# Two-layer transformer block on one core: four modulation pieces of the first layer ahead of its projection, eight inside its attention, and the bias table moved from the start to the feed-forward

### What does this kernel compute?

```python
m_lat = silu(c) @ w_mod[l] + b_mod[l]        # six vectors of 1024 for the latent rows
m_ctx = silu(c_ctx) @ w_mod[l] + b_mod[l]    # and for the context rows
sh1, sc1, ga1, sh2, sc2, ga2 = split(m_lat, 6)          # likewise for the context
h = rmsnorm(x, norm1_g[l]) * (1 + sc1) + sh1            # 512 rows
q, k, v, u, g = split(h @ w_in[l])                      # 1024 -> 1792
attn = softmax(rope(norm(q)) @ rope(norm(k)).T) @ v     # 8 heads, 2 key/value heads
gm = gelu(u) * (w_spatial @ groupnorm(gelu(g)) + b_s)
x = x + ga1 * (concat(attn, gm) @ w_out[l])
h = rmsnorm(x, norm2_g[l]) * (1 + sc2) + sh2
x = x + ga2 * (relu(h @ w_ff1[l]) ** 2 @ w_ff2[l])
```

### What does the change do?

1. The SyncE stream carries four pieces of `w_mod`, then the four chunks of `w_in`, then the other eight pieces.
2. The statistics, norms and transposes of the first layer's rows run between the second and third piece; the transposed rows are copied to `hT` unscaled. Once shift 1 and scale 1 are known, DVE (k below 5) and ACT (k from 5) scale and shift `hT` in place.
3. The eight other pieces run on TensorE inside attention, one for every four units; the transposed probabilities use two PSUM banks instead of three, and the third goes to the pieces.
4. The columns of shift 2 and scale 2, and the eight gate matmuls, come after the spatial product.
5. The one-hot matrix is loaded and the bias table formed and written during the second group of the first layer's feed-forward; ACT waits for the write at the start of the second layer.

```diff
+FIRST_MODS = 4
+REL_STEP = 4
+DVE_SHARE = 5
...
+        def deferred(n, after, layer):
+
+            e, due = divmod(n - after, 4)
+            return e if layer == 0 and due == 0 and 0 <= e < 12 - FIRST_MODS else None
...
# SyncE
-            for c in range(12):
+            for c in range(FIRST_MODS):
...
+                if layer == 0:
+                    for c in range(FIRST_MODS, 12):
+                        mod_chunk(0, c)
# GpSimd
-            load(onehot, A["onehot"], consts_in)
...
+                if layer:
+
+                    pool.wait_ge(h_ready, 2)
+                    load(onehot, A["onehot"], onehot_in)
+                    pool.wait_ge(emptied["rel"], 1)
+                    load(bias_rows, spread(brow, 1, P), bias_out)
+                pool.wait_ge(emptied["msum"], 24 if layer else FIRST_MODS)
...
-                if layer == 0:
-
-                    pool.wait_ge(emptied["rel"], 1)
-                    load(bias_rows, spread(brow, 1, P), bias_out)
# TensorE
-            for c in range(12):
-                modulation(c % 4)
-                if c:
-                    modulation_sum(c - 1, 4 + (c - 1) % 4)
-            modulation_sum(11, 7)
...
+            modulation(0)
+            modulation(1)
+            modulation_sum(0, 4)
+            norm_T(("xTv", "xTs"), lambda t: xn[:, t % 2, :], xn_ready, TILES)
+            modulation(2)
+            modulation_sum(1, 5)
+            modulation(3)
+            modulation_sum(2, 6)
+            modulation_sum(3, 7)
...
+                if layer == 0:
+                    pe.wait_ge(emptied["msum"], FIRST_MODS)
+                    columns_of(0, (0, 1), 0)
+                    pe.wait_ge(h1_ready, 2)
...
+                PTB = 3 if layer else 2
...
+                    if deferred(n, 2, layer) is not None:
+                        modulation(5)
+                    if deferred(n, 4, layer) is not None:
+                        modulation_sum(FIRST_MODS + deferred(n, 4, layer), 5)
...
+                if layer == 0:
+                    pe.wait_ge(emptied["msum"], 12)
+                    columns_of(0, (3, 4), 4)
+                    gates_of(0)
...
+                        if layer == 0 and g == 1 and step == REL_STEP:
+                            pe.wait_ge(onehot_in, 16)
+                            pe.wait_ge(*me.freed(7))
+                            fill("rel", nc.tensor.matmul(me.claim("rel", 7)[0:DH, 0:REL], rel[:, :], onehot,
+                                                         start=True, stop=True))
# ScalarE
+            act.wait_ge(modA_ready, 1)
+            for k in range(DVE_SHARE, KD):
+                for v in range(2):
+                    one = hT[:, k, v * SEQ:(v + 1) * SEQ]
+                    last = nc.scalar.activation(one, one, ACT.Identity, bias=modcol[:, 0, k, v:v + 1],
+                                                scale=modA[:, 0, k, v:v + 1])
+            last.then_inc(h1_ready, 1)
...
-                if layer == 0:
+                if layer:
+                    gates_out()
                     act.wait_ge(bias_out, 16)
-                norm_evac(0, TILES)
+                    norm_evac(0, TILES)
...
+                    if deferred(n, 4, layer) is not None:
+                        partials(FIRST_MODS + deferred(n, 4, layer), 5)
...
+                if layer == 0:
+                    gates_out()
# VectorE
+            row_stats(TILES)
+            for t in range(2):
+                row_norm(t, xn[:, t, :]).then_inc(xn_ready, 1)
+            dve.wait_ge(bmod_in, 16 * 12)
+            modulation(0, 0, 4)
+            for t in range(TILES):
+                dve.wait_ge(filled["xTv"], me.next("xTv"))
+                free("xTv", v.tensor_copy(hT[:, 0:4, t * P:(t + 1) * P],
+                                          bank[2 * t][:, :].rearrange("p (a n) -> p a n", a=4)))
+                if t + 2 < TILES:
+                    dve.wait_ge(filled["xTs"], t + 1)
+                    row_norm(t + 2, xn[:, t % 2, :]).then_inc(xn_ready, 1)
+            for c in range(1, FIRST_MODS):
+                modulation(0, c, 4 + c)
+            columns_in(0, (0, 1), 0)
+            dve.wait_ge(emptied["xTs"], TILES)
+            for k in range(DVE_SHARE):
+                for u in range(2):
+                    one = hT[:, k, u * SEQ:(u + 1) * SEQ]
+                    last = v.tensor_scalar(one, one, modA[:, 0, k, u:u + 1], modcol[:, 0, k, u:u + 1], ALU.mult, ALU.add)
+            last.then_inc(h1_ready, 1)
...
+                    if deferred(n, 6, layer) is not None:
+                        c = FIRST_MODS + deferred(n, 6, layer)
+                        modulation(0, c, 5)
...
+                if layer == 0:
+                    modulation(0, 11, 5)
...
+                if layer == 0:
+                    columns_in(0, (3, 4), 4)
```

More of the change, by code:

```diff
@@ L36 @@
 NE = NK * NK
-VECTORS, CONSTS = 8, 9
+VECTORS, CONSTS = 8, 8
 CHUNKS_A, CHUNKS_B = 84, 18
+FIRST_MODS = 4
+REL_STEP = 4
+DVE_SHARE = 5
 STEPS = [(0, 0)] + [s for c in range(1, 8) for s in ((0, c), (1, c - 1))] + [(1, 7)]
@@ L159, in build, with modt @@
         bias_rows = nc.dram_tensor("bias_rows", [DH, P, REL], F32).ap()
-        modrow = [kT[:, 0, :], kT[:, 1, :], wsT[:, :, :].rearrange("p g n -> p (g n)")]
-        bmod = [wide[:, 0:CH], wide[:, CH:2 * CH], ggain[:, :]]
-        modt = xn[:, :, CH:2 * CH]
+        modrow = [[kT[:, 0, :], xn[:, 0, 0:CH], xn[:, 1, 0:CH]],
+                  [kT[:, 0, :], kT[:, 1, :], wsT[:, :, :].rearrange("p g n -> p (g n)")]]
+        bmod = [[wide[:, 0:CH], gate[:, 1, 0, 0:CH], gate[:, 1, 0, CH:2 * CH]],
+                [wide[:, 0:CH], wide[:, CH:2 * CH], ggain[:, :]]]
+        modt_first = big[:, 0:2 * CH].rearrange("p (a n) -> p a n", a=2)
+        def modt(n):
+            return modt_first[:, n % 2, :] if n < FIRST_MODS else xn[:, n % 2, CH:2 * CH]
         z = big[:, 0:3072].rearrange("p (t n) -> p t n", t=TILES)
@@ L244, in build @@
         bias_out, bias_in, final_in = sem("bias_out"), sem("bias_in"), sem("final_in")
+        onehot_in, h1_ready = sem("onehot_in"), sem("h1_ready")
         cond_zero, modA_ready = sem("cond_zero"), sem("modA_ready")
@@ L317, in build, with shifts @@
         COLUMN = {0: 0, 1: 1, 3: 2, 4: 3}
-        SHIFTS = [[(kind, half) for kind in COLUMN for half in range(2) if (2 * kind + half) % 4 == g] for g in range(4)]
+        def shifts(g, kinds):
+            return [(kind, half) for kind in kinds for half in range(2) if (2 * kind + half) % 4 == g]
+        def deferred(n, after, layer):
+            e, due = divmod(n - after, 4)
+            return e if layer == 0 and due == 0 and 0 <= e < 12 - FIRST_MODS else None
         def heads_after(c, t, n):
@@ L444, in _ @@
                     q = 32 * (c % 4)
-                    load(bmod[c // 4][q:q + 2, :], A["b_mod"][layer:layer + 1, c * CH:(c + 1) * CH].broadcast_to([2, CH]),
+                    load(bmod[layer][c // 4][q:q + 2, :], A["b_mod"][layer:layer + 1, c * CH:(c + 1) * CH].broadcast_to([2, CH]),
                          bmod_in)
-                pool.wait_ge(emptied["msum"], me.at(12 * (layer + 1), "msum"))
+                if layer:
[4 more added lines that the diff above has]
+                pool.wait_ge(emptied["msum"], 24 if layer else FIRST_MODS)
                 for a in range(AH + AKV):
@@ L596, in modulation_sum, with columns_of @@
                 o = me.claim("msum", b)
-                fill("msum", nc.tensor.matmul(o[q:q + 32, :], fold[:, :], modt[:, n % 2, :], start=True, stop=True))
-            for c in range(12):
-                modulation(c % 4)
-                if c:
-                    modulation_sum(c - 1, 4 + (c - 1) % 4)
-            modulation_sum(11, 7)
[L605 to L612, removed]
+                fill("msum", nc.tensor.matmul(o[q:q + 32, :], fold[:, :], modt(n), start=True, stop=True))
+            def columns_of(layer, kinds, b):
                 for g in range(4):
                     q = 32 * g
-                    pe.wait_ge(*me.freed(1 + g))
-                    o = me.claim("modT", 1 + g)
-                    for n, (kind, half) in enumerate(SHIFTS[g]):
+                    pe.wait_ge(*me.freed(b + g))
+                    o = me.claim("modT", b + g)
+                    for n, (kind, half) in enumerate(shifts(g, kinds)):
                         c = 2 * kind + half
@@ L621, in _ @@
                             last = nc.tensor.matmul(o[:, 8 * n + 2 * i:8 * n + 2 * i + 2],
-                                                    modrow[c // 4][q:q + 2, i * P:(i + 1) * P], eye[q:q + 2, q:q + 2],
-                                                    start=True, stop=True)
+                                                    modrow[layer][c // 4][q:q + 2, i * P:(i + 1) * P],
+                                                    eye[q:q + 2, q:q + 2], start=True, stop=True)
                             if g == n == i == 0:
@@ L626, in _, with gates_of @@
                     fill("modT", last)
+            def gates_of(layer):
```

(85 more changed lines are left out.)

### What did one profiled run look like?

The page is one execution under the profiler, slowest core; times in us unless marked ns, Lnnn a source line. Parts: engine busy times, 40 slices in busy tenths (PEclk is TensorE's granted clock), DMA queues, the critical chain, the costliest instruction groups (busy, mean ns, idle before and its releaser), DMA issues.

```text
span 3452.1 us, 30589 instructions
## 1 busy us (share of the span) xinstructions
PE 2388.3 (69%) x9831; PEld 1555.6 (45%) x9831; DVE 1767.5 (51%) x3784; ACT 704.7 (20%) x1334; POOL 1118.7 (32%) x1103
## 2 busy tenths in 40 slices
PE   5599799998989899865443335559987543334555
PEld 1356577996569767652211112227766221111222
DVE  1134456764456521256667766442124667776654
ACT  1123233332323226011111001112501111000111
POOL 1000000000000000036666667750002666676665
PEclk9798899999889999987766677779999776667777
DMA  9320278643224432359989999972233999999997
GB/s 369 65 89 2 83 291 264 221 179 108 73 108 186 165 122 98 122 195 346 341 334 334 348 343 345 350 288 98 99 122 140 339 337 341 337 356 345 345 332 285
DMA packets 263140, 797.54 MB, mean 231 GB/s; under 512 B 20793, under 2 KB 23065, under 8 KB 262976
## 3 DMA queue, kind: packets, MB, share of 16 engines
q0 software_dynamic: 151264, 542.69, 43.1%
q1 hardware_dynamic: 110736, 250.62, 19.9%
q10 hardware_dynamic: 976, 2.22, 0.2%
HBM read 793.60 MB, written 1.84 MB: 230 GB/s over the span
## 4 chain that ended last, share of the span: by engine, by line
PE 54%; DVE 22%; POOL 8%; issue 8%; DMA 5%; DVEq 1%; ACT 1%; ACTq 0%; POOLq 0%; SPq 0%
PE bank L564 23%; PE bank L768 8%; POOL big L503 8%; PE bank L981 8%; PE bank L785 8%; DVE hT L1711 7%; DVE xn L1711 7%; DMA ring<-in_w_mod 2%; DMA big<-in_expert_u,picks 2%; DVEq L1239 1%; PE bank L690 1%; DMA big<-in_expert_v,picks 1%; PE bank L584 1%; DVE ring L1654 1%; DVE xn L1266 1%
## 5 line engine op out<-in xcount | busy, mean ns | idle before, releaser
L981 PE MATMUL bank<-big,hT 128*128 128x512 f32 x1536 | 697.4, 617 | 854.1 <-ACT hT L1228 854.1
L981 PEld LDWEIGHTS bank<-big,hT 128*128 128x128 f32 x1536 | 303.5, 199 | 1248.0 <-ACT hT L1228 875.6
L503 POOL DMA_INDIRECT big<-in_expert_u,picks x512 | 548.6, 1072 | 825.4 <-DVE picks L1698 617.3
L503 POOL DMA_INDIRECT big<-in_expert_v,picks x512 | 528.1, 1032 | 316.6 <-issue 147.6
L564 PE MATMUL bank<-hT,ring 128*128 128x256 f32 x1792 | 406.2, 385 | 6.9 <-ACT hT L1137 3.1
L1743 DVE SCALAR_TENSOR_TENSOR xn<-big,dots,xn 128x1024 f32<-128x1024 f32 x128 | 165.2, 1291 | 478.4 <-DMA big<-in_expert_v,picks 474.0
L564 PEld LDWEIGHTS bank<-hT,ring 128*128 128x128 f32 x1792 | 341.0, 193 | 54.3 <-issue 8.7
L1711 DVE CUSTOM_DVE_ANT_0 xn<-big,gate 128x1024 f32<-128x1024 f32 x256 | 313.8, 1226 | 88.4 <-DMA big<-in_expert_u,picks 58.3
L1711 DVE CUSTOM_DVE_ANT_0 hT<-big,gate 128x1024 f32<-128x1024 f32 x256 | 313.0, 1223 | 21.2 <-DMA big<-in_expert_u,picks 14.2
L564 PE MATMUL bank<-ring,hT 128*128 128x512 f32 (+1 forms) x736 | 293.5, 559 | 36.6 <-issue 33.2
L1476 DVE TENSOR_TENSOR w_lo<-ring,w_hi 128x1024 fp32r<-128x1024 f32 x192 | 233.7, 1222 | 144.7 <-ACT w_hi L1129 143.6
(11 more groups left out here) (244 smaller groups left out, 2753.1 us busy)
## 6 DMA issues: line engine op xcount, KB each, us to landing
ring<-in_w_ff SPq DMA_DIRECT2D x48, 2048.0 KB, 7.5
ring<-in_w_in SPq DMA_DIRECT2D x26, 2048.0 KB, 9.1
ring<-in_w_mod SPq DMA_DIRECT2D x24, 2048.0 KB, 12.8
ring<-in_w_out SPq DMA_DIRECT2D x8, 2048.0 KB, 7.8
ring<-in_w_query SPq DMA_DIRECT2D x8, 2048.0 KB, 11.8
big<-in_expert_u,picks POOLq DMA_INDIRECT x512, 6.3
big<-in_expert_v,picks POOLq DMA_INDIRECT x512, 6.2
ring<-in_w_diff_o SPq DMA_DIRECT2D x2, 2048.0 KB, 7.6
```

Of the source, the lines that this page charges most:

```text
L503: pool.indirect_dma_start(out=expert[s], out_offset=None, in_=tables[v], in_offset=bass.IndirectOffsetOnAxis(ap=picks[:, t, k:k + 1], axis=0),
L981: last = nc.tensor.matmul(outs[half][:, :], diag[:, n, :], expert[j][:, half * CH:(half + 1) * CH], start=False, stop=False, skip_group_ch ...
```

### How long did it take before?

| what | value |
|---|---|
| time, median of 3 runs | 3460.22 us (3456.41 to 3461.89) |
| profiled execution, its own time / its span | 3453.8 us / 3452.1 us |
| busy over the span: PE, DVE, ACT, POOL | 69%, 51%, 20%, 32% |
| chain of waits, 81.36 to 88.80 us | 7.44 us of PE at L621, the small matmuls that turn shifts and scales into columns |
| row statistics and their inverse roots, on DVE | 90.24 to 98.48 us |
| projection of the first layer | 138.8 to 239.4 us |
| attention of the first layer | about 242 to 318 us |
| granted clock, 146 to 284 us / 292 to 315 us | 1.00 / 0.50 |

### What happened to the run time?

The edit saved 2.3% of the run time.

The changed kernel takes 3381.82 us (median of 4 runs, 3377.46 to 3385.86) against 3460.39 us before. The ratio is 0.9774, with a 95% interval of 0.9758 to 0.9791, so it is faster by 78.6 us, 2.3%. The forecast was 3411 us, with 3392 to 3432 as its range: the direction was right, and the gain was larger than the range allowed. The profiled execution took 3385.9 us, its span is 3383.9 us.

What follows compares the result with a forecast made beforehand. The start was taken as bound by twelve weight pieces, then the bias table's write, and from the projection to attention's end by TensorE. The terms -89 + 28 + 11 + 1 = -49 gave 3411 us, range 3392 to 3432.

Steps and rivals of the forecast that it cites:

- The start: Before the first projection: table write and eight pieces leave the path, so the projection begins at about 50 us, 89 us earlier.
- What follows the fourth piece: Before the projection: two sums, half of the 7.4 us of column matmuls and scaling in place, ending at about 50 us.
- Attention: Eight deferred pieces with their sums on TensorE in attention, part at clock 0.50: 28 us given back.
- a clock kept high: Second half of attention: if the added work kept the clock high, some 15 us would come off; no separate chance given.
- The gates: After the spatial product: eight gate matmuls, 8.5 us, with column copies and transposes no longer overlapping DVE, cost 11 us.
- The two banks: Attention: two PSUM banks for the probabilities cost nothing, as the copy two units back has already been waited for.
- the table's new place: First layer's feed-forward: the bias table's matmul costs 1 us, and its write is hidden there.
- The sum: Whole kernel: -89 + 28 + 11 + 1 = -49, so 3411 us.

### Why the forecast had the direction right and the gain too small

**Main cause of the outcome.** The kernel gained 78.6 us (3460.39 to 3381.82) because the first layer's projection starts at 46.6 us instead of 138.8. The runs split these 92.2 us. Moving the bias table alone brought the start to 108.9 us, so ScalarE's wait for the write of the table was worth 29.9 us. With the row norms and transposes early and half of the shift and scale columns put off as well, but all twelve pieces of `w_mod` still first, it was 89.1 us, another 19.8. Putting off eight of the pieces gives the other 42.5. Of the 92.2 us, 12.8 went back in attention and 5.6 between the spatial and the output product.

**The start: right but for one term.** The forecast put the projection at 50 us, 89 us earlier; it came at 46.6. It had the third and fourth piece delayed from 36.7 to about 42 us by the four tiles of transposes. In the trace they were done at 37.2 us: the transposes filled time in which TensorE had waited for weights before, and both pieces ran at full clock, together with two sums in 4.5 us, where the old fourth piece alone had taken 3.31 at the low one. What follows the fourth piece took 9.4 us, for 8 forecast.

**Attention: the step that failed.** The forecast said that the eight pieces put into attention would make it 28 us longer. It took the granted clock that attention had before as given (four pieces at full clock and four at half of it make 35 us, less what moves past the low stretch), and named a clock kept high, worth 15 us, only as a side case. Measured, the pieces and sums took 25.1 us of TensorE, and attention grew by only 12.8, because its 32 units (one head and one tile of rows each) shrank from 77.6 to 65.3 us. Before, the granted clock was 0.50 from about 290 us to the end of attention at 319. TensorE was recorded as busy all that time, so the table of busy shares showed no room, and yet a pair of its 256-wide score matmuls took 1.22 us instead of 0.70. In the changed kernel the low stretch is some 10 us, and it ends with a piece:

```profile
206.42 0.66 PE L585 MATMUL bank<-big 128*128 128x64 f32 x4 [0.57 <-ACT big L1168]
...
211.37 1.22 PE L726 MATMUL bank<-kT,big 64*128 64x256 f32 x2
...
213.88 3.58 PE L605 MATMUL bank<-ring,cond 128*32 128x512 f32 x16
217.38 0.70 PE L726 MATMUL bank<-kT,big 64*128 64x256 f32 x2
```

This PE timeline of the changed kernel shows the gap, the score matmuls at 1.22 us, the piece of 16 passes at half speed, and the score matmuls at 0.70 us behind it. Other runs bear the cause out. With all twelve pieces first, attention took 77.8 us and was at 0.50 to its end. With one such group of 16 passes added to that kernel as pure extra work, attention took 74.5 us instead of 77.8. And with VectorE's inverse root cut into slices, so that TensorE's gap of 2.31 us became 0.18, the old kernel's attention took 64.1 us instead of 77.6 with the clock at 1.00. The same slices in the changed kernel removed the gap of 0.57 us, and attention took 84.8 us instead of 90.4, at 1.00 throughout, in one run. So the gap set off the low stretch and a dense group of wide matmuls ended it. Why a gap of 0.57 us did so here, while one of 0.51 us in the old kernel with slices did not, stays open.

The Trainium skill, "TensorE: Matmul & The Clock Gate", section "What's actually happening", says that the throttled state is the default and that activity releases it. The Trainium skill, same page, section "A second HAM failure mode: psum-queue depth-cycling", says that short idle times between groups of matmuls make the clock swing between its two levels. The traces agree with the second: the score matmuls took 1.22 us after single gaps of 2.31 and 0.57 us. They agree with the first in part: a piece brought the matmuls back to 0.70 us, but the narrow units did not within the 29 us that TensorE was recorded as busy with them before.

**The gates: over-priced.** The forecast added 11 us for the late columns and gates between the spatial and the output product, with up to 8.5 us for the eight gate matmuls, from a duration of 1056 ns recorded at low clock. It was 5.6 us. All 16 passes, most of them of 587 ns, fit into 2.48 us, and ScalarE's copies of 4.03 us set the pace:

```profile
245.17 2.48 PE L647 MATMUL bank<-xn,pickv 2*128 2x512 f32 x16
...
246.33 4.03 ACT L1098 ACTIVATE gate<-bank 128x512 f32<-128x512 f32 x8 [7.68 <-PE bank L647]
248.05 5.31 PE L778 MATMUL bank<-eye,big 128*128 128x128 f32 x32 [0.39 <-ACT gate L1098]
```

The gate rows lie at four different partition offsets, 32 apart. By the Trainium skill, "TensorE: Matmul & The Clock Gate", "Part 3: Packing small matmuls — row/col tiling", small matmuls on different row groups run at the same time; the trace agrees, as 16 x 0.587 = 9.4 us of passes took 2.48 us.

**The two banks and the table's new place: about right.** The forecast had two PSUM banks for the transposed probabilities, in place of three, cost nothing. With all twelve pieces first, also on two banks, attention took 77.8 us, against 77.6 before on three. The stretch from the output product to the end of the first block, with the table's matmul and write in it, grew by 1.9 us for 1 forecast. With the table moved alone it grew by 6.0 us, 2.2 of them in the second layer's attention, so this term is known to some us only.

**The sum.** -92.2 - 0.4 + 12.8 + 5.6 + 1.9 = -72.3 us in the traces, for -49 forecast. Of the 23 us missed, 15 are the clock in attention, 5 the gates and 3 the start. The medians differ by 6 us more than these stretches. The traced executions lie 6.6 us below and 4.0 us above their medians, the unchanged second block alone varied between 2266.9 and 2274.7 us from trace to trace, and these 6 us stay unplaced.

### What carries over to other kernels?

Before pricing work that is added to a busy stretch of TensorE, read the granted clock window by window: where it is low and the matmuls are narrow, a dense group of wide ones can pay for part of itself. Then look for the gap just ahead of the fall. Here it was one VectorE block of twelve small operations, and slicing it took 22.6 us off the old kernel, and the changed kernel ran once in 3364.1 us with it. When a start-up stretch is full of waits, list what the first large product really needs, and let everything else come after it.

### What did the runs show of the hardware?

- TensorE's clock fell from 1.00 to 0.50 after idle gaps of 2.31, 2.30, 0.57 and 0.56 us amid units with narrow matmuls. It did not fall after gaps of 0.18, 0.51 and 0.40 us amid the same units in the old kernel with the inverse root in slices, nor after 0.40 us at 236 us in the changed one. At the start of attention, idle time of 1.7 us in 8 us, amid 512-wide units, left it at 1.00 (238 to 246 us before). So a gap alone does not settle it, and what does is open.
- A low clock that began in this attention ended each time in a dense run of matmuls: 3.58 and 3.53 us of 512-wide passes within it, or the 32 matmuls of the spatial product behind it. Those are only 128 wide, so that width is what counts is not shown.
- A matmul recorded as busy says nothing of its clock: in the windows from 292 to 315 us before, TensorE was busy all the time at 0.50.
